# A streaming encoder step on eight cores: all keys and queries ahead of the attention loop, a key tile for eight heads, another split of the modulation sums between VectorE and GpSimd

## What was changed

The key tile KT grows from four heads to eight. All eight queries (written in pairs into one PSUM bank) and all keys are made ahead of the first scores. The loop makes the scores of the next head around the transposes of this one. VectorE has no ada tile in the loop: of the 13 tiles there, GpSimd keeps 7, and VectorE does its own ahead of it (3, 6 and 4 in place of 2 and 5); GpSimd starts its first product after VectorE's last. The maximum over the key tiles is one `tensor_reduce` in place of three `tensor_tensor`. The queries' norm takes one VectorE instruction in place of six. At the front, one tile of the ordered loads and the third slot of x change places with others, and some small steps change their order.

```diff
-ADA_FIRST, ADA_PANELS, ADA_VALUES, ADA_OUT, ADA_LAST = KD, 2, 5, 4, KD
-ADA_HEAD = (1, 2, 3, 4, 6)
+ADA_FIRST, ADA_PANELS, ADA_VALUES, ADA_UQ, ADA_HEADS, ADA_OUT, ADA_LAST = KD, 3, 6, 4, HEADS - 1, 4, KD
...
-    order = [("gain", n) for n in range(KD - 1)] + [("ada", next(ada)), ("gain", KD - 1)]
+    order = [("gain", n) for n in range(HALF_KD + 1)] + [("ada", next(ada))] + [("gain", n) for n in range(HALF_KD + 1, KD)]
...
-SLOTS_AFTER = {("gain", 3): (0,), ("gain", 4): (1,), ("gain", 6): (2,), ("gain", 7): (3,), ("ada", 1): (4, 5), ("ada", 2): (6, 7)}
+SLOTS_AFTER = {("gain", 3): (0,), ("gain", 4): (1, 2), ("gain", 7): (3,), ("ada", 1): (4, 5), ("ada", 2): (6, 7)}
...
-        KT = at("KT", [P, 4, NS], F32, xk0)
+        KT = at("KT", [P, HEADS, NS], F32, xk0)
...
@@ tensor
-            keys(0, 0)
-            keys(0, 1)
-            pe.wait_ge(cq_normed, KQ)
-            for h in range(HEADS - UQ_LATE):
-                query(h)
-
+            for p in range(NPAIR):
+                if p == NPAIR // 2:
+                    pe.wait_ge(cq_normed, 1)
+                    for h in range(HEADS):
+                        query(h)
+                keys(p, 0)
+                keys(p, 1)
+
+            scores(0, range(KT_TILES))
             for h in range(HEADS):
-                scores(h, range(6))
+                last = h == HEADS - 1
+                if last:
+                    pe.wait_ge(k_kept, 4 * NPAIR)
+                    output(0, 0)
+                else:
+                    scores(h + 1, range(4))
+                turn_maxima(h)
+                if last:
+                    output(1, 0)
+                else:
+                    scores(h + 1, range(4, KT_TILES))
+                spread_maxima(h)
                 if h:
-                    spread_maxima(h - 1)
-                scores(h, range(6, KT_TILES))
-                if h >= 2:
-                    mix_values(h - 2)
-                else:
-                    for i in range(UQ_LATE // 2):
-                        query(HEADS - UQ_LATE + UQ_LATE // 2 * h + i)
-                more_keys = h // 2 + 1 < NPAIR
-                if more_keys:
-                    keys(h // 2 + 1, h % 2)
-                else:
...
-                    output(h - HEADS + 2, 0)
-                turn_maxima(h)
-            mix_values(HEADS - 2)
-            spread_maxima(HEADS - 1)
+                    mix_values(h - 1)
...
@@ scalar
             for h in range(HEADS):
-                keep_scores(h)
...
-                if h >= 1:
-                    exponentials(h - 1)
-                if h // 2 + 1 < NPAIR:
-                    keep_keys(h // 2 + 1, h % 2)
-                add_ada()
-            exponentials(HEADS - 1)
+                if h + 1 < HEADS:
+                    keep_scores(h + 1)
+                exponentials(h)
+                if h:
+                    add_ada()
...
@@ vector
-            for i in range(KQ):
-                dve.scalar_tensor_tensor(CN[:, i, :], CQ[:, i, :], vec(V_QG + i), RQ[:], ALU.mult, ALU.mult).then_inc(cq_normed, 1)
+            dve.tensor_tensor(CN[:], CQ[:], RQ[:].unsqueeze(1).broadcast_to([P, KQ, W]), ALU.mult).then_inc(cq_normed, 1)
...
+            for p in range(NPAIR):
+                rotate_queries(p)
+                if p < ADA_UQ // 2:
+                    ada()
+            for _ in range(ADA_UQ // 2):
+                ada()
...
-                dve.tensor_tensor(MT[:], SS[h % 3][:, 0:4, :], SS[h % 3][:, 4:8, :], ALU.max).then_inc(max_step, 1)
-                dve.wait_ge(max_step, 2 * h + 1)
-                dve.tensor_tensor(MT[:, 0:2, :], MT[:, 0:2, :], MT[:, 2:4, :], ALU.max).then_inc(max_step, 1)
-                dve.wait_ge(max_step, 2 * h + 2)
-                dve.tensor_tensor(MP[:, h % 2, :], MT[:, 0, :], MT[:, 1, :], ALU.max).then_inc(max_part, 1)
+                dve.tensor_reduce(MP[:, h % 2, :], SS[h % 3][:].rearrange("p t q -> p q t"), AX_X, ALU.max).then_inc(max_part, 1)
...
-            for h in range(HEADS + 1):
-                if h:
-                    shift(h - 1)
-                if h < HEADS:
-                    maxima(h)
...
-                if h >= 2:
-                    divide(h - 2)
-                if h < HEADS:
-                    if h in ADA_HEAD:
-                        half_ada()
-                    top_maxima(h)
-                    if h in ADA_HEAD:
-                        half_ada()
-            divide(HEADS - 1)
+            maxima(0)
+            for h in range(HEADS):
+                top_maxima(h)
+                if h >= 2:
+                    divide(h - 2)
+                shift(h)
+                if h + 1 < HEADS:
+                    maxima(h + 1)
+            divide(HEADS - 2)
+            divide(HEADS - 1)
...
@@ gpsimd
             pool.memset(VV[:, :, :, VH:2 * VH], 1.0).then_inc(v_ones, 1)
+            pool.wait_ge(ada_summed, vector_sums(FROM_HEADS - 1))
```

More of the change, by code:

```diff
@@ L75 @@
 N_ADA = 5 * KD
-FROM_HEADS = ADA_FIRST + ADA_PANELS + ADA_VALUES
+FROM_HEADS = ADA_FIRST + ADA_PANELS + ADA_VALUES + ADA_UQ
 HALF_KD = KD // 2
@@ L95 @@
 NRAW = 12
[L98 to L103, removed]
-        if h in ADA_HEAD:
[L105 to L111, removed]
+POOLED = range(FROM_HEADS, FROM_HEADS + ADA_HEADS)
+assert FROM_HEADS + ADA_HEADS + ADA_OUT + ADA_LAST == N_ADA
 def load_order():
     ada = iter(range(N_ADA))
-    order = [("gain", n) for n in range(KD - 1)] + [("ada", next(ada)), ("gain", KD - 1)]
+    order = [("gain", n) for n in range(HALF_KD + 1)] + [("ada", next(ada))] + [("gain", n) for n in range(HALF_KD + 1, KD)]
     order += [("ada", next(ada)) for _ in range(ADA_FIRST - 1)]
@@ L123, in load_order @@
         order.append(("w", S_IN + n))
-    order += [("uk", 0), ("ada", next(ada))]
+    order += [("uk", 0)] + [("ada", next(ada)) for _ in range(ADA_VALUES)]
     for h in range(N_UQ):
-        if h < ADA_VALUES - 1:
+        order.append(("w", S_UQ + h))
+        if h % 2 and h // 2 < ADA_UQ // 2:
             order.append(("ada", next(ada)))
-        order.append(("w", S_UQ + h))
-    order += [("ada", next(ada)) for _ in range(HEADS + len(ADA_HEAD))]
+    order += [("ada", next(ada)) for _ in range(ADA_UQ // 2 + ADA_HEADS)]
     for m in range(N_OUT):
@@ L153 @@
 TILES = 3
-UQ_BANKS, UQ_LATE = (2, 7), 4
+UQ_BANKS = (2, 7)
 VALUE_BANKS = (2, 7)
@@ L452, in junk_of @@
         def junk_of(n):
-            return EARLY_JUNK if n < ADA_FIRST else JUNK
+            return EARLY_JUNK if n < ADA_FIRST else PROD[0] if n < FROM_HEADS else JUNK
         def in_bank(n):
@@ L496, in _ @@
                     sp.dma_start(RAWK[i][:], d_in[i]).then_inc(kvw_loaded[i], 16)
-                if (kind, n) == ("gain", 6):
-                    sp.dma_start(COND[:], d_cond[None].broadcast_to([P, 2, D])).then_inc(cond_loaded, 16)
                 for k in SLOTS_AFTER.get((kind, n), ()):
+                    if k == 2:
+                        sp.dma_start(COND[:], d_cond[None].broadcast_to([P, 2, D])).then_inc(cond_loaded, 16)
                     sp.dma_start(XK[:, k], d_x[:, k]).then_inc(x_loaded[k], 16)
@@ L565, in _, with kv_product @@
             turn_group(0)
-            def kv_product(k):
+            def kv_product(k, halves=(0, 1)):
                 c = slice(k * P, (k + 1) * P)
                 pe.wait_ge(x_lo, k + 2 if k else 1)
-                order = [(h, i) for i in range(N_KV) for h in range(2)] if k == 0 else [(h, i) for h in range(2) for i in range(N_KV)]
+                order = [(h, i) for i in range(N_KV) for h in halves] if k == 0 else [(h, i) for h in halves for i in range(N_KV)]
                 for h, i in order:
@@ L583, in kv_product @@
                         mm.then_inc(kv_full, 1)
-                if k < KD - 1:
+                if k < KD - 1 and 1 in halves:
                     mm.then_inc(kv_step, 1)
@@ L588, in _ @@
             for k in range(KD):
[L589 to L592, removed]
+                if k == HALF_KD - 1:
+                    for n in range(HALF_KD + 1, KD):
+                        first_gain(n)
+                    kv_product(k, (0,))
                     turn_group(1)
+                    kv_product(k, (1,))
+                else:
+                    kv_product(k)
                 if k == KD - 3:
@@ L647, in _ @@
                 j, part = divmod(n - KQ, 3)
-                if n == 2:
+                if n == 3:
                     latent_sums()
-                if n == 3:
+                if n == 4:
                     own_sums()
-                if n == 4:
+                if n == 5:
                     spread_latents()
@@ L691, in query @@
             def query(h):
[L693 to L696, removed]
+                p = h // 2
+                if p >= len(UQ_BANKS) and h % 2 == 0:
+                    pe.wait_ge(q_copied, p - len(UQ_BANKS) + 1)
+                    pe.wait_ge(uq_kept, p - len(UQ_BANKS) + 1)
+                product(PS[:, UQ_BANKS[p % len(UQ_BANKS)], h % 2 * W:(h % 2 + 1) * W], S_UQ + h, [CN[:, k, :] for k in range(KQ)])\
```

(99 more changed lines are left out.)

13 lines of the change are left out of this document (3 added, 10 removed).

## What the kernel has to compute

```python
def layer(x, c, ...):
    mod = jax.nn.silu(c) @ w_ada + b_ada              # 6 x 1024 values for each of two streams
    sh1, sc1, g1, sh2, sc2, g2 = jnp.split(mod[:, None, :], 6, axis=-1)
    h = rms_norm(x, norm_mix_g) * (1 + sc1) + sh1
    mix = hybrid_mixer(h, ...)                        # attention heads beside a gated convolution
    x = x + g1 * mix
    h = rms_norm(x, norm_ffn_g) * (1 + sc2) + sh2
    return x + g2 * ((jax.nn.silu(h @ w_gate) * (h @ w_up)) @ w_down)

def hybrid_mixer(h, ...):
    c_q, c_kv, k_r, u, g_b, g_c = jnp.split(h @ w_in, ...)
    q = (rms_norm(c_q, q_norm_g) @ w_uq).reshape(B, S, 8, 64 + 32)    # last 32 rotated
    latent = rms_norm(c_kv, kv_norm_g)                                # 256 wide, past ones ahead
    kv = (all_latent @ w_ukv).reshape(B, T, 8, 64 + 64)
    p = softmax(mask((q_nope . k_nope + q_rope . k_rope) * 96 ** -0.5))   # by chunks of 64
    attn = p @ v
    gated_in = g_c * u
    y_conv = g_b * conv3(gated_in)
    return concatenate([attn, y_conv]) @ w_out
```

## The kernel as it stood

| | before |
|---|---|
| time, median of 3 runs | 383.18 us (382.03 to 402.35) |
| profiled execution, its own time | 381.89 us |
| span of its slowest core (of 8: 375.1 to 379.9) | 379.9 us |
| granted TensorE clock of that core, mean | 0.924 |
| PE busy | 329.9 us (87%) |
| DVE busy | 213.3 us (56%) |
| ACT busy | 126.3 us (33%) |
| POOL busy | 49.5 us (13%) |
| bytes moved | 86.85 MB, mean 229 GB/s |
| first scores of head 0 | at 147.98 us |
| last reciprocal of the attention (RC, L1438) in the chain of waits | at 231.24 us, 0.98 us |
| first long run of the FFN's products in the chain | at 259.63 us |

### Profiler output for the unedited kernel

How to read it: one execution, slowest core, us unless ns; L and a number is a source line. 1 busy time by engine, 2 the same in 40 slices (tenths; PEclk the granted TensorE clock), 3 DMA queues, 4 the chain that set the end, 5 groups by cost and what they waited for, 6 DMA issues and landing times.

```text
span 379.9 us, 6835 instructions; the slowest of 8 cores (375.1 to 379.9 us)
## 1 busy us (share of the span) xinstructions
PE 329.9 (87%) x2320; PEld 299.2 (79%) x2320; DVE 213.3 (56%) x400; ACT 126.3 (33%) x262; POOL 49.5 (13%) x29
## 2 busy tenths in 40 slices
PE   3799989789999959929797878799999999999991
PEld 0254979689989859818596877688999999999991
DVE  0164897954985994697897786935533540111012
ACT  1265713562401832744647531263000000000002
POOL 0000000000100060450928610000000000001110
PEclk9969996987999996977768799999999999999998
DMA  7999999833679628542333131996999999999701
GB/s 182 307 339 301 336 265 365 296 124 113 223 240 309 229 70 299 163 187 111 112 111 110 57 110 58 283 319 233 317 318 323 354 340 303 334 333 341 267 3 57
DMA packets 24705, 86.85 MB, mean 229 GB/s; under 512 B 2904, under 2 KB 3480, under 8 KB 24544
## 3 DMA queue, kind: packets, MB, share of 16 engines
q1 hardware_dynamic: 24672, 86.41, 69.1%
HBM read 85.70 MB, written 0.70 MB: 227 GB/s over the span
## 4 chain that ended last, share of the span: by engine, by line
PE 52%; DVE 16%; issue 15%; DMA 6%; ACT 6%; SPq 3%; DVEq 1%; ACTq 0%
PE PS L550 26%; PE PS L863 10%; DMA RAW<-w_ada 6%; PE PS L761 4%; DVE JUNK L1157 3%; PE PS L726 2%; DVE MT L1414 2%; DVE EARLY_JUNK L1157 1%; PE PS L747 1%; DVE RC L1438 1%; ACT XA L1103 1%; PE PS L579 1%; SPq L492 1%; ACT SS L1073 1%; ACT PROD L899 1%
## 5 line engine op out<-in xcount | busy, mean ns | idle before, releaser
L550 PE MATMUL PS<-H,RAW 128*128 128x132 f32 x640 | 72.7, 276 | 0.5 <-ACT H L1120 0.3
L550 PEld LDWEIGHTS PS<-H,RAW 128*128 128x128 f32 x640 | 72.2, 190 | 1.0 <-issue 1.0
L1157 DVE SCALAR_TENSOR_TENSOR JUNK<-RAW,COND 128x1024 f32<-128x1024 f32 x48 | 69.7, 1453 | 3.1 <-DVE MOD L1172 0.2
L1541 POOL TENSOR_TENSOR PROD<-RAW,COND 128x1024 f32<-128x1024 f32 x16 | 42.6, 2678 | 77.7 <-ACT PROD L899 43.8
L863 PE MATMUL PS<-AB,RAW 128*128 128x132 f32 x352 | 40.6, 276 | 0.0
L863 PEld LDWEIGHTS PS<-AB,RAW 128*128 128x128 f32 x352 | 40.1, 190 | 0.0
L550 PE MATMUL PS<-HO,RAW 128*128 128x134 f32 (+1 forms) x288 | 37.2, 290 | 1.1 <-DVE MIX L1359 0.6
L550 PEld LDWEIGHTS PS<-HO,RAW 128*128 128x128 f32 x288 | 36.2, 202 | 1.6 <-issue 1.6
L1515 DVE TENSOR_TENSOR AB<-PS,SL 128x132 f32<-128x132 f32 x20 | 5.9, 295 | 44.8 <-PE PS L550 44.8
L1126 ACT ACTIVATE SL<-PS 128x132 f32<-128x132 f32 x20 | 5.6, 281 | 63.6 <-PE PS L550 63.6
L528 PE MATMUL PS<-RAW,CS 128*2 128x512 f32 x32 | 18.8, 742 | 7.8 <-DMA RAW<-w_ada 7.8
(11 more groups left out here) (162 smaller groups left out, 484.4 us busy)
## 6 DMA issues: line engine op xcount, KB each, us to landing
RAW<-w_ada SPq DMA_DIRECT2D x48, 512.0 KB, 8.1
RAW<-w_gu SPq DMA_DIRECT2D x44, 512.0 KB, 11.3
RAW<-w_down SPq DMA_DIRECT2D x22, 512.0 KB, 14.2
RAW<-w_in SPq DMA_DIRECT2D x18, 512.0 KB, 5.4
XK<-x_slots SPq DMA_DIRECT2D x8, 512.0 KB, 21.6
RAW<-w_out SPq DMA_DIRECT2D x8, 512.0 KB, 3.7
RAW<-w_uq SPq DMA_DIRECT2D x8, 384.0 KB, 6.5
RAWK<-w_in SPq DMA_DIRECT2D x3, 512.0 KB, 13.9
```

What stands on the lines that cost most here:

```text
L550: mm = pe.matmul(dst, RAW[raw_of(s)][:, k * P:(k + 1) * P], t, start=k == 0, stop=k == len(tokens) - 1)
L1157: dve.scalar_tensor_tensor(junk_of(n)[:], RAW[g % NRAW][:], 1.0, COND[:, st, :], ALU.mult, ALU.mult, accum_out=MOD[:, tile_of(n), st:st + ...
L1541: pool.tensor_tensor(PROD[st][:], RAW[g % NRAW][:], COND[:, st, :], ALU.mult).then_inc(ada_product, 1)
```

## Expected

It took the attention loop as bound by VectorE and its round with TensorE. Eight heads from 158 us (45 us) plus 3 end at 206 against 232; 5 of these 26 us come off: 361.5 us, range 353 to 372.

## On the chip

Faster: a run takes 5.7% less time than it did.

The kernel after takes 361.0 us (median of 4 runs), against 382.6 us for the kernel before beside it; the ratio is 0.943, with a 95% interval of 0.939 to 0.947. Its profiled execution took 360.86 us, and the span of its slowest core is 359.1 us (cores: 356.4 to 359.1 us, clock 0.963 to 0.978).

The account below looks back on a forecast made before the run.

Parts of the forecast that it names:

- Main cause: Attention loop, 133 to 232 us: bound by VectorE (busy 26.4 of 30 us) and its round with TensorE, VectorE stretched beside GpSimd.
- Ahead of the loop: Before the first scores: keys and queries take TensorE 22.4 us, first scores at about 156 us, VectorE's ada tiles end near 158.
- The pace of a head: In the loop: GpSimd and ScalarE's tile sets 5.6 us a head; VectorE about 5.3, TensorE about 5.0 at full clock.
- The reduction of 1056 elements: VectorE's maximum over the key tiles in each head: about 1.2 us, estimated from the subtraction's size.
- the transposes and hand-overs: Rest of VectorE's list per head in the loop: 1.15 us of the about 5.3 us a head.
- GpSimd's product: GpSimd's work on a tile in the loop: 2.68 us each, two and a hand-over making 5.6 us.
- Behind the last head: End of the attention loop: 3 us for the last product and division.
- The clock: 5 us taken off the 26 us gain for a clock staying partly low and VectorE's denser work ahead of the loop.
- The summed end of the last division: End of the attention: eight heads from 158 us are 45 us, plus 3, giving 206 us against 232.
- Behind the loop: After the attention: output projection and FFN move up unchanged.
- The front: Start of the kernel: its reorder and the queries' shorter norm bring at most 1 us.

## Review

### Why the prediction was right, and where its steps were not

The prediction named 361.5 us, and 361.0 us were measured. The cause it named held, but its sum let the wrong engines set the pace of a head and put too little behind the last head, and that the total came out so near is partly luck: 5 us taken off for other reasons covered both.

**Main cause.** The attention loop was bound by VectorE and its exchange with TensorE, and VectorE's list there was long and held up by GpSimd. From head 0's first maximum to head 7's it took 71.1 us before and takes 41.7 us after. Of the 71.1, VectorE spent 19.3 us on ten half ada tiles (1.93 us each, against 1.225 undisturbed) and 9.0 us on seven second steps of the maximum (1.28 us each, against 0.43). Putting only four ada tiles back beside GpSimd cost some 9 us (spans of cores 4 to 7 366 to 370 us, against 356 to 358), and putting only the maximum's three steps back cost 12 us (372.98 us, one run), though they need 1.64 us unhindered and the reduction 2.07. Each alone takes back some half of the gain.

**It isn't the whole cause.** The kernel before with VectorE's side of the change alone, ada tiles ahead and one reduction, took 376.98 us: 5.6 of the 21.6 us by the slowest core, 8.3 of 19.9 by the median one (368.8 against 377.1 before and 357.2 after). With all queries ahead as well it took 369.9 us (median core 366.2). So the queries bring 7.1 us by the slowest core and 2.6 by the median one. Inside the loop two of them had taken 5.22 us in place of 2.86 at the low clock, and some cores lagged; with the queries ahead none does. The 8.9 us from there to 361.0 divide so in the traces: the first maximum comes 2.9 us earlier (158.15 against 161.06), with the queries rotated in pairs and ada tiles between them, and the seven rounds are 5.8 us shorter (41.7 against 47.5). Undone singly in the kernel after, the keys ahead cost 2.1 us of the rounds (five of eight half pairs put back) and the scores a head ahead 3.7, and the kernels took 1.5 and 3.3 us more.

**Ahead of the loop: right.** Forecast were first scores at about 156 us and VectorE's last ada tile near 158; measured 155.38 and 158.1 us. TensorE's 22.4 us of keys and queries filled the time in which VectorE did its tiles. With VectorE's side of the change alone, where fewer were ahead, TensorE stood 10.79 us.

**The pace of a head: the step that failed.** The prediction let GpSimd and ScalarE set 5.6 us a head, with VectorE at about 5.3. The steady round is 5.84 us and is VectorE's with TensorE in turn: reduction, transposes, second maximum, division, subtraction. When the reciprocal was left out, the values being multiplied with another tile, the round fell to 5.32 us, below the 5.6; GpSimd still waited for ScalarE, and ScalarE only for VectorE's subtraction. Three terms were mis-sized. The reduction of 1056 elements was put at 1.2 us, from the subtraction's 1.24, and takes 2.07; the transposes and hand-overs, left with 1.15 us of the 5.3, take 0.83. GpSimd's product was put at its old mean of 2.68 us, and takes 2.37 once VectorE leaves it alone. The Trainium skill, in "VectorE: DVE Perf Modes", section "Rules for kernel authors", calls `tensor_reduce` the slowest operation of this engine; the trace agrees as far as the subtraction over as many elements goes (2.07 us against 1.25), but by the element the reciprocal is slower, with 0.98 us for 132.

**Behind the last head: too little.** The sum put 3 us behind head 7 for the last product and division. From the end of head 7's subtraction to the end of the last division it takes 5.9 us (205.8 to 211.7): the division of head 6, which still stands there, 3.12 us of waiting for the product, and the last division.

**The clock: right in direction.** The forecast took 5 us off for a partly low clock and denser work of VectorE ahead of the loop. The granted clock was 0.77 and 0.50 from 158 to 170 us, where TensorE waited 1.82 us for the first maximum and 1.76 for the second, and 1.00 from 176 us on. The summed end of the last division was 206 us, and it came at 211.7. Of these 5.9 us (the sum is 205.8 before rounding) the first two rounds at the low clock, 6.0 and 6.75 us in place of 5.6, hold 1.6, the other five rounds 0.9, and the stretch behind head 7's first maximum 3.3 (11.9 us in place of 8.6); the denser work ahead cost nothing that shows. So the 5 us were about right as a sum and mostly not for their reasons. The Trainium skill, in "TensorE: Matmul & The Clock Gate", section "What's actually happening", says that the default state is throttled and that activity releases the throttle; by that rule, long waits of TensorE are paid twice, and the trace of the kernel before agrees, with 0.76 in the stretch where TensorE was busy 18.8 of 30 us.

**Behind the loop: right.** 28.4 us from the last reciprocal to the FFN in both kernels. The front, put at 1 us at most, brought next to nothing: the same run of input panels begins at 114.49 us before and at 114.24 after.

### What to carry to other kernels

In a loop where two engines hand work to each other, list what each one does per turn and move out whatever isn't part of the turn, but only where the other engine has work ready to cover it: here four ada tiles of VectorE cost 1.1 us ahead of the loop, beside keys and queries, and 8.8 us inside it. Beside a busy GpSimd, choose VectorE instructions by their operands and not by their undisturbed time: one reduction of 2.07 us beat three steps of 1.64 us by 12 us of the kernel. Look at the median core beside the slowest one: they price the same step differently. Undo each part alone and also build the change up from the old kernel, since the two ways give different prices.

### What the runs showed of the hardware

- VectorE instructions with two operands in SBUF are held while GpSimd multiplies two SBUF operands, whatever their size: a half ada tile takes 1.20 or up to 3.25 us, 132 columns of a maximum 0.30 or 2.26, 32 rows of a rotation 0.29 or 2.26. A reduction (1.99 to 2.13 us), a reciprocal (0.97 to 0.98) and a subtraction with one operand in PSUM (1.24 to 1.26) take their time in every case. The Trainium skill, in "SBUF — State Buffer", section "SBUF: two separate sides", describes an exclusive lock on a port pair, held for the whole instruction; the traces agree, as a hold lasts about as long as what is left of a product: with the maximum in three steps GpSimd's two products run from 202.31 to 207.04 us, some 2.37 each, and the step that starts at 202.58 ends at 204.84.
- It works both ways: GpSimd's products took 2.34 to 3.33 us before, with ada tiles of VectorE beside them, and 2.35 to 2.38 us after.
- A reduction over eight elements 132 times takes 2.07 us, one over 128 elements twice (256 in all) 0.42 us, and a subtraction over the same 1056 elements 1.25 us: short rows or the stride between their elements seem to have a price of their own, which no run here measured by itself.
